# Twenty token blocks transposed by DMA, norms queued ahead of value copies, attention gates placed by a time model, merge banks counted from zero

## The diff under test

From the fourteenth block on (number 13 and later, 20 blocks), the transpose is a transposing DMA from `xn` to `hTo` or `hTp`, issued on SyncE's queue three blocks ahead; its TensorE transposes and its VectorE copy are gone. In iterations from 10 on the norm is listed before the value projection's copy. The root function of an attention group notes a time at which the power should be done, and a gate is not placed before it; a task of the other list is placed instead, or none. The filler of the end, and after it the merge, count their banks from 0.

```diff
--- before.py
+++ after.py
@@ -590,8 +590,23 @@
                 return [("hT", 4 * t + d) for d in range(4)]
             return [("hTp", t % 2, d) for d in range(4)]
 
+        def by_dma(n):
+            return n >= 13
+
+        def dma_transpose(n):
+
+            if n >= NBLK or not by_dma(n):
+                return
+            kd, i = blocks[n]
+            nb = n % NXN
+            if kd == 0:
+                dst = hTo[:, :, i * 128:(i + 1) * 128]
+            else:
+                dst = hTp[(i // 4) % 2][:, :, (i % 4) * 128:(i % 4 + 1) * 128]
+            p.op("sp", (lambda e: e.dma_start_transpose(out=dst, in_=xn[nb])), reads=[("xn", nb)], writes=[hname(n)], dma=f"tr{n % 4}")
+
         def transpose_of(n):
-            if n >= NBLK:
+            if n >= NBLK or by_dma(n):
                 return
             kd, i = blocks[n]
             rows = 32 if kd == 2 else 128
@@ -703,9 +718,10 @@
                     stats_of(n + 3)
                     norm_of(n + 2)
                 stats_of(n + 4)
+                norm_of(n + 3)
+                dma_transpose(n + 3)
                 if kd != 2:
                     vproj(n)
-                norm_of(n + 3)
             if n == 4:
                 more_loads()
             if n == NBLK - 4:
@@ -1020,9 +1036,12 @@
             return len(order) * 0.0567
 
         side = []
+        ready = {}
         t_done = set()
         over = [False]
         last_maps = []
+
+        GATE = 0.351
 
         def epilogue(s, h, g):
             ob = g % 2
@@ -1073,6 +1092,7 @@
                      reads=[("ms0", ob), ("l", ob)], writes=[("ms", ob)])
                 p.op("pool", (lambda e: e.tensor_tensor(out=RS, in0=MS, in1=S_NEGH, op=ALU.pow)),
                      reads=[("ms", ob), ("negh",)], writes=[("rs", ob)])
+                ready[ob] = T["dve"] + 0.65 + 1.7
 
             def gate(qb):
                 while g not in z_done:
@@ -1107,7 +1127,7 @@
             side.append((g, 0.35, rstd))
             side.append((g, None, None))
             for qb in range(4):
-                side.append((g, 0.35, lambda qb=qb: gate(qb)))
+                side.append((g, GATE, lambda qb=qb: gate(qb)))
             side.append((g, 0.0, trans))
 
         def drain(upto):
@@ -1223,10 +1243,17 @@
                     else:
                         if T["dve"] + side[0][1] > room:
                             break
+                        if side[0][1] == GATE and ready[side[0][0] % 2] > T["dve"]:
+                            if not chain or T["dve"] + chain[0][1] > room:
+                                break
+                            _, cost, fn = chain.pop(0)
+                            fn()
+                            T["dve"] += cost
+                            continue
                         _, cost, fn = side.pop(0)
                     T["dve"] += cost
                     fn()
-        fill.banks = list(range(8))
+        fill.banks, fill.turn = list(range(8)), 0
         over[0] = True
         run_hot()
         drain(g)
```

## The program it belongs to

```python
h = rms_norm(x, g_pre)
q, k, v, z_a, cb, cc, cx, z_c, ga, gc = split(h @ w_in)        # 512 columns each, ga and gc 1024
# differential attention, 4 heads x 2 maps x 64, causal, ALiBi
a = softmax(q0 @ k0.T) - lam * softmax(q1 @ k1.T)
o = rms_norm(a @ v, subln_gain) * (1 - lam_init)
y_attn = (o * silu(z_a)) @ w_attn_o
u = causal_depthwise_conv(cc * cx, conv_w)                     # width 3
y_conv = ((cb * u) * silu(z_c)) @ w_conv_o
y = sigmoid(ga + b_a) * y_attn + sigmoid(gc + b_c) * y_conv
out = x + rms_norm(y @ w_out, g_post)
```

## Where the time went without the edit

| what | value |
|---|---|
| time, median of 3 (lowest to highest) | 822.03 us (821.25 to 823.7) |
| the profiled execution: time, span of its slowest core | 822.22 us, 820.6 us |
| PE busy | 761.7 us (93%) |
| ACT busy | 426.0 us (52%) |
| DVE busy | 375.5 us (46%) |
| POOL busy | 126.1 us (15%) |
| the chain that ended last | PE 78%, DVE 8%, issue 5%, ACT 5%, DMA 3%, POOL 1% |
| L601, transposes on PE, of all 33 blocks | busy 20.9 us |
| L617, their copies out of PSUM on DVE, x33 | busy 22.3 us, 676 ns each |
| L573, norms on DVE, x33 | busy 42.4 us, 1284 ns each |
| L1074, the power on POOL, x16 | 1032 ns each (median) |
| DMA issues `arena<-x_perm` on SyncE's queue, 512 KB each, x48 | 6.2 us from issue to landing |

### Profiler output for the unedited kernel

How to read it: one execution, slowest core, us unless ns; L and a number is a source line. 1 busy time by engine, 2 the same in 40 slices (tenths; PEclk the granted TensorE clock), 3 DMA queues, 4 the chain that set the end, 5 groups by cost and what they waited for, 6 DMA issues and landing times.

```text
span 820.6 us, 16438 instructions; the slowest of 8 cores (815.3 to 820.6 us)
## 1 busy us (share of the span) xinstructions
PE 761.7 (93%) x5900; PEld 409.2 (50%) x5900; DVE 375.5 (46%) x834; ACT 426.0 (52%) x640; POOL 126.1 (15%) x141
## 2 busy tenths in 40 slices
PE   4899999999999998997989899998899999999996
PEld 1454555445565656555455565655444444444442
DVE  3656565412554546446355554545642222222344
ACT  2455444266777775676667677766222222222443
POOL 1100000100000000000000010000223333332564
PEclk9999999999999999999999999999999999999999
DMA  8964330350000000010100001000292222220496
GB/s 193 246 175 138 122 103 26 67 88 2 1 3 14 15 14 14 2 15 13 27 1 3 14 15 27 2 1 3 55 202 39 39 39 39 39 39 1 161 312 246
DMA packets 18561, 52.43 MB, mean 64 GB/s; under 512 B 2705, under 2 KB 3089, under 8 KB 18226
## 3 DMA queue, kind: packets, MB, share of 16 engines
q0 software_dynamic: 7776, 16.78, 13.3%
q1 hardware_dynamic: 10562, 34.34, 12.7%
q10 hardware_dynamic: 144, 0.26, 0.1%
HBM read 59.76 MB, written 8.39 MB: 83 GB/s over the span
## 4 chain that ended last, share of the span: by engine, by line
PE 78%; DVE 8%; issue 5%; ACT 5%; DMA 3%; POOL 1%; DVEq 0%; SPq 0%; ACTq 0%; POOLq 0%
PE psum L1263 13%; PE psum L1017 12%; PE psum L735 12%; PE psum L638 10%; PE psum L957 8%; PE psum L1316 7%; PE psum L1270 7%; PE psum L624 6%; ACT arena L986 4%; PE psum L780 2%; PE psum L601 1%; DMA arena<-w_wide 1%; DMA arena<-x_perm 1%; DVE arena L1064 1%; POOL arena L1074 1%
## 5 line engine op out<-in xcount | busy, mean ns | idle before, releaser
L986 ACT ACTIVATE arena<-psum 128x1024 bf16<-128x1024 f32 (+1 forms) x348 | 268.7, 838 | 104.0 <-PE psum L957 103.5
L1017 PE MATMUL psum<-arena 128*128 128x130 bf16 x2176 | 159.5, 222 | 12.4 <-DVE arena L998 8.2
L1017 PEld LDWEIGHTS psum<-arena 128*128 128x128 bf16 x2176 | 127.3, 98 | 71.7 <-issue 65.0
L735 PE MATMUL psum<-arena 128*128 128x512 bf16 x512 | 125.8, 380 | 2.9 <-DVE arena L1050 1.3
L1263 PE MATMUL psum<-arena 128*128 128x512 bf16 x512 | 117.1, 382 | 2.0 <-DVE arena L872 2.0
L1275 ACT ACTIVATE arena<-psum,arena 128x512 f32<-128x512 f32 x64 | 44.0, 687 | 125.1 <-PE psum L1263 125.1
L957 PE MATMUL psum<-arena 64*128 64x512 bf16 (+3 forms) x640 | 89.8, 350 | 16.1 <-ACT arena L986 15.6
L1279 DVE SCALAR_TENSOR_TENSOR arena<-arena,psum 128x512 f32<-128x512 f32 x64 | 43.9, 687 | 116.5 <-PE psum L1270 116.5
L638 PE MATMUL psum<-arena 128*128 128x512 bf16 x384 | 88.6, 379 | 0.0
L1263 PEld LDWEIGHTS psum<-arena 128*128 128x128 bf16 x512 | 50.3, 98 | 63.3 <-issue 4.0
L624 PE MATMUL psum<-arena 128*128 128x512 bf16 x256 | 64.0, 394 | 7.7 <-DVE arena L571 4.6
(11 more groups left out here) (87 smaller groups left out, 612.4 us busy)
## 6 DMA issues: line engine op xcount, KB each, us to landing
arena<-x_perm SPq DMA_DIRECT2D x48, 512.0 KB, 6.2
arena<-w_chunk POOLq DMA_DIRECT2D x40, 256.0 KB, 4.9
out_own<-arena SPq DMA_DIRECT2D x15, 512.0 KB, 4.6
arena<-w_y POOLq DMA_DIRECT2D x8, 256.0 KB, 5.8
arena<-wo_r POOLq DMA_DIRECT2D x1, 2048.0 KB, 20.8
arena<-w_wide POOLq DMA_DIRECT2D x4, 256.0 KB, 10.7
arena<-w_wide POOLq DMA_DIRECT2D x1, 1024.0 KB, 13.2
arena<-gpost SPq DMA_DIRECT2D x1, 512.0 KB, 5.9
```

Source lines behind the costliest of these rows:

```text
L735: p.op("pe", (lambda e: e.matmul(bank(bk), lhsT=lhs(kc), rhs=rhs(kc), start=(kc == 0), stop=(kc == n - 1))), reads=rd, writes=[("bank", bk)])
L986: p.op("act", (lambda e, a0=a0, a1=a1, c0=c0, c1=c1, bias=bias: e.activation(out=PT[sl][:, a0:a1, c0 * 128:c1 * 128], in_=psum[:, a0:a1, c ...
L1017: p.op("pe", (lambda e, kd=kd, m=m, cb=cb, acc=acc, first=first, vj=vj: e.matmul(acc, lhsT=PT[sl][:, 2 * kd + m, cb * 128:(cb + 1) * 128], ...
```

## A guess before measuring

The prediction took TensorE as the bound in the block stage, busy all 20.00 us from 100 to 120 us. It summed 822.0 - 9.0 + 1.0 - 1.5 - 1.5 = 811 us, with a range of 803.5 to 819 us.

## Measured

New time over old: 0.9908, so faster.

| | before | after |
|---|---|---|
| time, median | 821.76 us (821.25 to 823.7, 4 runs) | 815.32 us; undisturbed runs 812.96, 815.28 and 815.35 |
| ratio of after to before, 95% interval | | 0.9908 (0.9879 to 0.9937) |
| the profiled execution: time, span of its slowest core | 822.22 us, 820.6 us | 815.35 us, 813.8 us |
| mean span of the eight cores | 817.55 us | 810.1 us |
| DVE busy, slowest core | 375.5 us | 362.1 us |

One further run of after, 840.32 us, had one die at a lower clock and is left out of the ratio. The ratio is worth 822 x 0.0092 = 7.6 us; by its interval 5.2 to 9.9 us. The mean spans of the eight cores, each from one profile, differ by about the same, 7.45 us.

A forecast was written before the change was run, and what follows sets the result against it.

The forecast's parts named there:

- -9.0 us for the transposes: Block stage: each block's eight transposes cost 0.45 us of TensorE's stream; twenty blocks without them give 9.0 us.
- +1.0 for transfers not quite hidden: Block stage: the transposing transfers are taken as hidden, with up to 1 us lost at the ends.
- -1.5 for the gates: Attention: gates placed later take perhaps a fifth of TensorE's 8.2 us of waits for VectorE's masks, some 1.5 us.
- -1.5 for the banks: Turn to the merge: banks from 0 keep the first merge tile off the bank VectorE copies last, 1.5 us gained.
- 10.7 us from the issue of a transfer to its use: Block stage: each transfer must land within about 2.5 blocks of some 4.3 us, behind a load taking 6.2 us.
- the earlier norms: Block stage: norms listed earlier lie off the path and give nothing by themselves.
- The other outcome that the forecast named: Block stage: transfers over 4.3 us pile up; at 6 us per block 34 us lost, kernel 853 us; chance of slower 0.15.

## Afterwards

### Why the prediction was right, and where the sum was off

**The main cause.** The kernel became 7.6 us faster (ratio 0.9908, 0.9879 to 0.9937) because twenty blocks' transposes left TensorE's stream in a stage in which TensorE hardly ever stands idle (0.5 us of 131.9 before). From the first key projection to the first score matmul it took 131.9 us before and 122.3 us after, on every core. With the TensorE transposes put back beside the transfers, and VectorE's copies still gone, that stretch took 131.2 to 131.3 us and the kernel 822.4 us, as before: so it was TensorE's time, not VectorE's. The whole kernel gained less than the stage, because the new count of the merge's banks cost some 2.4 us.

The forecast was 811 us, the sum of -9.0 us for the transposes, +1.0 for transfers not quite hidden, -1.5 for the gates and -1.5 for the banks; 815.3 us was measured. Its largest term and the reason for it held. The other two gains did not come, one of them was a loss, and that the transfers stayed hidden was owed in part to a piece of the change that the forecast had called worthless.

**The term of 9.0 us held.** It was 20 blocks x 0.45 us, with 0.45 read as the distance from the first transpose to the next matmul and not as the 0.61 us that the group spans. The run with the transposes put back returned 131.25 - 122.3 = 8.95 us in that stretch. The other 0.65 us of the stage are what that run did not return; before, one value projection waited 0.5 us there for a reciprocal on VectorE, a wait that is gone with the change, with or without the transposes put back.

**The transfers were hidden, but not for free.** The forecast allowed 10.7 us from the issue of a transfer to its use. That was too much for the first ones: on the five cores where the records tell it, the first five transfers had 6.0 to 7.5 us, the later ones 9.1 to 16.5. They landed in 3.0 to 7.9 us, with medians of 4.7 to 5.3 on the eight cores, and on those five the closest landed 0.6 us ahead of its use. TensorE never waited for one in the block stage of the changed kernel, so the 1 us set aside was not used; but in the kernel that leaves out only the bank reset one core did wait, 0.9 us. The margin was thin.

The forecast also called the earlier norms worth nothing. That was wrong: with the transfers alone and the norms in their old place the stretch took 124.5 us in the median and up to 126.2, and TensorE stood up to 2.8 us on one core for transfers. The norm waited behind a copy that itself waited for TensorE, which put the transfer 2.2 us later. An operation off the path came onto it once a longer transfer hung on it. The other outcome that the forecast named, transfers that take more than a block's time each and pile up, did not come, although the DMA engines' share rose from 0.36 to 1.07 between 80 and 100 us.

**The gates gave TensorE nothing in the attention.** The forecast took 1.5 us from the waits for masks. They did fall, by 1.0 us, but TensorE waited more for exponentials (15.6 to 17.4 us), and the attention took 409.8 us in the median where it was 409.25, a difference within what a single fall of the clock more or less makes (cores with two falls took 408.1 us, with three 409.8). With the gates alone it took 409.35 us, with the same exchange of waits; the whole kernel then measured 1.1 us less (0.2 to 1.9), which the median stretches do not explain. VectorE's own wait for the power, at which the new placing aimed, did not shrink either: 16.1 us before, 16.5 after. The step that failed is to take a part of one wait as gain, with a second engine's wait right beside it on the same matmuls.

**The banks cost time, and this is most of the missing gain.** The forecast counted 1.5 us of gain, from keeping the first merge tile off a bank that VectorE empties late. The wait of 1.35 us was that of a filler tile ahead of the merge, and it did go: the first merge tile started 1.5 us sooner after the last scores. But VectorE's chain of last squares, gates and bank copies sets when the later banks come free, and that chain did not move: it reached the copy for which the second group of transposes waits 16.4 us after the last scores in either case. So that group waited 2.4 us instead of 0.9, and the second merge tile waited 2.0 us as before. The chain itself holds two waits of 1.35 and 1.31 us for the power on GpSimd, with and without the reset; no run shortened them.

The idle time was not removed, only shifted next to another, and right behind it the clock fell: granted 0.50, the lower level of 1.2 GHz, from 590 to 595 us on core 0 of the kernel before with this line alone, and the sixteen matmuls of the second merge tile took 6.0 us instead of 3.6 in the changed kernel. That part of the turn took 7.6 us instead of 5.2. That the reset brings the low clock was shown by setting and removing that line; that it does so through the idle stretches lying together is the likely reading, and was not tested by itself. The reset alone made the kernel 2.5 us slower (ratio 1.003, 1.0019 to 1.004), and leaving it out of the changed kernel gave 812.45 us (ratio 0.9875, 0.9855 to 0.9896). So a forecast of -1.5 us was +2.4 us, 3.9 us off, more than the 11 - 7.6 = 3.4 us by which the whole sum missed. The gates were another 2 us off by the medians, and the block stage, at -9.6 us where the forecast had -9.0 + 1.0, gave 1.6 us back.

The Trainium skill, page "TensorE: Matmul & The Clock Gate", section "What's actually happening", says that the throttled clock is the default and that activity lifts it; the trace agrees, the clock fell after a stretch of the profile in which TensorE was busy 2.13 us of 5 (3.71 with the old banks), and was back at 0.86 in the mean of 595 to 600 us, with TensorE busy 4.95 us of 5. How near a kernel is to such a fall was not shown: with the old banks the clock stayed at full at this place on six of eight cores before, but fell on five of eight in the run with the transfers alone. With the reset it fell on all eight cores of each of three kernels.

In all, on the marks' medians: -9.6 us in the block stage, +0.55 in the attention, -1.5 and +1.5 and +2.4 at the turn, -0.3 behind it, -6.95 us, against 7.6 us by the ratio and 7.45 us by the mean span of the cores.

### What to carry to other kernels

Where one engine is never idle, count what leaves its stream from start to start of the neighbours, times the blocks: that number held here, 9.0 us forecast and 8.95 returned. When a step moves to a slower but hidden path, look again at everything ahead of it on the other engines, since its lead time is now worth more than it was, and count the lead of each transfer by itself: here the first ones had 6 us and the later ones up to 16. Before removing a wait, find the chain that ends the next wait: if it doesn't move, the gain is given back there, and the clock can be lost on top, as it was here behind two idle stretches of 2.4 and 2.0 us that came close together.

### What the runs showed of the hardware

A transposing transfer cost the DMA engines more than a plain load of the same bytes, and it moved them in much smaller packets. The line of SyncE's DMA queue in the changed kernel, core 6 (packets, MB, share of 16 engines' span):

```profile
q1 hardware_dynamic: 31682, 39.58, 17.0%
```

Before, the queue had 10562 packets, 34.34 MB and 12.7%. The twenty transposes added 21120 packets (1056 each), 5.24 MB and 0.170 x 813.8 - 0.127 x 820.6 = 34.1 us of all 16 engines, 1.7 us each: 154 GB/s, where the plain transfers of that queue had 34.34 MB / 104.2 us = 330 GB/s. The packet records say where it goes. Of each transfer's packets 1024 carry 256 bytes, the plain loads' mostly 4096. A transposing packet of 256 bytes took 18 ns in the median, as the 128 plain ones of that size did in the kernel before, and 24 ns in the mean, with the queue busier; one of 4096 bytes took 159 ns in the median. So the records point to the size of the packets as the cost, and not to the transposing. The Trainium skill, page "Advanced Engine Details and Errata", section "X-Bar Transpose (TRN2)", says that transposing DMAs are as fast as regular ones on TRN2; here they took twice the engine time for a byte of the large loads beside them, and the measurement decides. Against plain packets of the same 256 bytes they were as fast.
